# A fused two-layer decoder with 32 routed experts: a place of 96 slots instead of a spare place, other resident experts, more halved loads

**Trace summary.** How to read it: one execution, slowest core, us unless ns; L and a number is a source line. 1 busy time by engine, 2 the same in 40 slices (tenths; PEclk the granted TensorE clock), 3 DMA queues, 4 the chain that set the end, 5 groups by cost and what they waited for, 6 DMA issues and landing times.

```text
span 723.8 us, 9615 instructions
## 1 busy us (share of the span) xinstructions
PE 685.5 (95%) x3422; PEld 336.7 (47%) x3422; DVE 311.6 (43%) x823; ACT 164.4 (23%) x401; POOL 68.7 (9%) x94
## 2 busy tenths in 40 slices
PE   5999999899999999996999999989999999999966
PEld 3477445635444424342345855545544444234512
DVE  2278653654533412222252976456544333122303
ACT  2014442222111201111221054231212321121201
POOL 1046202000000000000010551310000000000000
PEclk9999999999999999997999999999999999999989
DMA  9990574298999999999799308733979999999992
GB/s 349 438 398 2 200 334 175 73 369 324 404 425 422 427 427 426 426 423 421 322 422 429 147 0 360 301 115 118 421 321 405 428 422 428 422 427 422 431 417 107
DMA packets 25041, 241.22 MB, mean 333 GB/s; under 512 B 2784, under 2 KB 3168, under 8 KB 4768
## 3 DMA queue, kind: packets, MB, share of 16 engines
q1 hardware_dynamic: 24992, 240.58, 80.3%
HBM read 239.52 MB, written 1.05 MB: 332 GB/s over the span
## 4 chain that ended last, share of the span: by engine, by line
PE 83%; DMA 9%; DVE 4%; SPq 1%; issue 1%; ACT 1%; DVEq 0%
PE bank L755 26%; PE bank L784 12%; PE bank L630 7%; DMA ring<-experts 7%; PE bank L531 7%; PE bank L727 7%; PE bank L543 6%; PE bank L796 5%; PE bank L557 4%; DMA ring<-w_in 2%; PE bank L769 1%; PE bank L745 1%; PE bank L613 1%; PE bank L584 1%; PE bank L599 1%
## 5 line engine op out<-in xcount | busy, mean ns | idle before, releaser
L755 PE MATMUL bank<-ring,tokens 128*64 128x512 f32 (+1 forms) x704 | 190.9, 607 | 0.0
L1371 DVE TENSOR_SCALAR slot_home<-bank 128x256 fp32r<-128x256 f32 x26 | 11.0, 425 | 199.2 <-PE bank L771 199.2
L784 PE MATMUL bank<-ring,act_turned 128*64 128x512 f32 (+1 forms) x352 | 95.9, 598 | 0.9 <-ACT act_turned L1662 0.9
L755 PE MATMUL bank<-slot,tokens 128*64 128x512 f32 (+1 forms) x192 | 92.0, 620 | 0.0
L755 PEld LDWEIGHTS bank<-ring,tokens 128*64 128x64 f32 (+1 forms) x704 | 52.3, 127 | 72.1 <-issue 72.1
L755 PE MATMUL bank<-gate_up_slot,tokens 128*64 128x512 f32 (+1 forms) x160 | 74.5, 620 | 0.0
L1662 ACT COPY act_turned<-bank 128x256 f32<-128x256 f32 x26 | 9.7, 372 | 274.1 <-PE bank L771 274.1
L727 PE MATMUL bank<-selection,token_parts 128*128 128x256 f32 x448 | 65.8, 292 | 0.0
L727 PEld LDWEIGHTS bank<-selection,token_parts 128*128 128x128 f32 x448 | 56.6, 190 | 18.2 <-issue 18.0
L630 PE MATMUL bank<-area,hT 128*128 128x512 f32 x128 | 59.8, 605 | 0.2
L531 PE MATMUL bank<-ring,hT 128*128 128x512 f32 x128 | 56.1, 595 | 1.2 <-DMA ring<-w_in 1.0
(11 more groups left out here) (278 smaller groups left out, 845.0 us busy)
## 6 DMA issues: line engine op xcount, KB each, us to landing
ring<-experts SPq DMA_DIRECT2D x38, 2048.0 KB, 20.5
ring<-experts SPq DMA_DIRECT2D x56, 1024.0 KB, 19.1
gate_up_slot<-experts SPq DMA_DIRECT2D x10, 2048.0 KB, 22.1
slot<-experts SPq DMA_DIRECT2D x10, 2048.0 KB, 12.4
ring<-w_in SPq DMA_DIRECT2D x16, 1152.0 KB, 16.4
slot<-experts SPq DMA_DIRECT2D x16, 1024.0 KB, 11.4
hT<-experts SPq DMA_DIRECT2D x10, 1024.0 KB, 21.0
area<-w_out SPq DMA_DIRECT2D x2, 4096.0 KB, 29.4
```

The source lines that it names most:

```text
L755: mm = pe.matmul(bank[0][c:c + w, :], xT[:, p.par, k, p.off + c:p.off + c + w], up_w[slot_of(j)][:, k * 2 * FF:(k + 1) * 2 * FF], start=False,
L784: mm = pe.matmul(bank[1 + h][c:c + w, :], ag[:, k, c:c + w], down_w[slot_of(j)][:, k * D + h * 512:k * D + h * 512 + 512], start=(k == 0), ...
L1371: dve.tensor_scalar(home[:, :], bank[2][:, 0:SEQ], 0.0, None, ALU.is_gt).then_inc(home_ok.sem, 1)
```

**Starting point.**

- median of 3 runs: 724.72 us (724.62 to 729.31)
- the profiled execution: 725.97 us, its span 723.8 us
- granted TensorE clock, mean of the span: 0.982
- TensorE (PE) busy: 685.5 us, 95% of the span
- VectorE (DVE) busy: 311.6 us, 43%
- bytes moved: 241.22 MB, mean 333 GB/s
- expert stage of layer 1: from about 137 to 365 us; of layer 2 from about 492 to 718 us

**Computes.**

```python
def _moe(h, router_w, router_b, w_gate_up, b_gate_up, w_down, b_down):
    ...
    logits = t.astype(jnp.float32) @ router_w.astype(jnp.float32) + router_b.astype(jnp.float32)
    top_val, top_idx = lax.top_k(logits, TOP_K)      # TOP_K = 4 of 32
    gates = jax.nn.softmax(top_val, axis=-1)
    ...
    gu = jnp.einsum('nrd,ndf->nrf', xb, w_gate_up[block_e]) + b_gate_up[block_e][:, None, :]
    gate = jnp.minimum(gu[..., :EXPERT_FF], SWIGLU_LIMIT)
    up = jnp.clip(gu[..., EXPERT_FF:], -SWIGLU_LIMIT, SWIGLU_LIMIT)
    act = (up + 1.0) * gate * jax.nn.sigmoid(SWIGLU_ALPHA * gate)
    y = jnp.einsum('nrf,nfd->nrd', act, w_down[block_e]) + b_down[block_e][:, None, :]
    ...
    out = jnp.einsum('tkd,tk->td', y_assign, gates.astype(y.dtype))

def reference(x, ...):
    for l in range(DEPTH):                           # DEPTH = 2
        h = _rms_norm(x, norm1_g[l])
        proj = h @ w_in[l]
        ...                                          # pooling, recurrence, attention -> mix
        x = x + mix @ w_out[l]
        x = x + _moe(_rms_norm(x, norm2_g[l]), router_w[l], router_b[l],
                     w_gate_up[l], b_gate_up[l], w_down[l], b_down[l])
    return x
```

**Modification.**

- The spare place goes; group 8, before of widths 64, 32 and 32 (one of them the spare), has a place of 96 for the fullest of the sorted experts and one of 32. The place of 96 is computed as a tile of 64 and one of 32, with the same weights.
- The six fixed experts are numbers 20 to 25 instead of 0 to 5, and they use ring slots 0 to 5 in order.
- The gate-up refills of ten places (those behind groups 0 to 3) come in two halves, the first after half of the group's products; before it was four places (groups 0 and 1).
- SyncE reads the expert numbers ahead of its wait for the group.
- At the start, the constants come in two parts, and the first row of w_in in three: its q and k columns first.

```diff
@@ -30,7 +30,8 @@
 DN = (FF // P) * D
 SLOT = GU + DN
 RING = 6
-FIXED = 6
+HALVED = 10
...
@@ -38,20 +39,18 @@
 
 G2, RW, RB = 0, 8, 264
 NB = 296
-TWO, FOUR, MIXED = (64, 64), (32, 32, 32, 32), (64, 32, 32)
-LAYOUT = (TWO, TWO, TWO, FOUR, TWO, TWO, TWO, TWO, MIXED, TWO, FOUR, TWO, FOUR)
+TWO, FOUR, WIDE = (64, 64), (32, 32, 32, 32), (96, 32)
+LAYOUT = (TWO, TWO, TWO, FOUR, TWO, TWO, TWO, TWO, WIDE, TWO, FOUR, TWO, FOUR)
 GROUPS, BATCHES = len(LAYOUT), (len(LAYOUT) + 1) // 2
-N = E + 1
-SPARE = sum(len(w) for w in LAYOUT[:LAYOUT.index(MIXED) + 1]) - 1
-SPARE_W = 32
 W_IN_ROWS = (3, 4, 5, 6, 7, 0, 1, 2)
+
+HEAD_C = P + DEPTH * KD
 
 JOBS = 17
 JOB_SLOT = 2
 SORT_STEPS = 12
 ROUTER_STEPS = 15
-SPARE_STEPS = 10
-LIST_STEPS = SPARE_STEPS + 22
+LIST_STEPS = 22
 ATANH_TERMS = 9
 
 
...
@@ -78,20 +72,21 @@
         self.n, self.widths = n, LAYOUT[n]
         s0 = sum(len(w) for w in LAYOUT[:n])
         self.members = range(s0, s0 + len(self.widths))
-        self.tiles = [(s, sum(self.widths[:i]), self.widths[i]) for i, s in enumerate(self.members)]
-        self.alike, self.w, self.e0 = len(set(self.widths)) == 1, self.widths[0], place_of(s0)
+        self.spans = [(s, sum(self.widths[:i]), self.widths[i]) for i, s in enumerate(self.members)]
+        self.tiles = [(s, c + a, min(w - a, 64)) for s, c, w in self.spans for a in range(0, w, 64)]
+        self.alike, self.w, self.e0 = len(set(self.widths)) == 1, self.widths[0], s0
         self.batch, self.first, self.off = n // 2, n % 2 == 0, n % 2 * P
...
...
 
 def slot_of(s):
 
-    return (s - 1) % RING
+    return s % RING
 
 
...
 
-    return 2 if RING <= j < RING + 4 else 1
+    return 2 if RING <= j < RING + HALVED else 1
 
 
...
         xT_dve, xT_act = counter("xT_by_dve", 2 * BATCHES), counter("xT_by_act", 2 * BATCHES)
-        gu_half = counter("gate_up_half_product", 2)
+        gu_half = counter("gate_up_half_product", 4)
...
         def _(sp_):
-            sp_.dma_start(cst[:, :], consts).then_inc(consts_in.sem, 16)
+            sp_.dma_start(cst[:, 0:HEAD_C], consts[:, 0:HEAD_C]).then_inc(head_in.sem, 16)
...
                         sp_.wait_ge(*dn_ps.at(l - 1, 2 * done))
-                    sp_.dma_start(win[:, k, :], one(w_in, l)[:, k * IN_W:k * IN_W + IN_W]).then_inc(win_in[k].sem, 16)
+                    if l == 0 and i == 0:
+                        for cols in (slice(768, 1792), slice(0, 768), slice(1792, IN_W)):
+                            sp_.dma_start(win[:, k, cols], one(w_in, l)[:, k * IN_W + cols.start:k * IN_W + cols.stop]
+                                          ).then_inc(first_qk_in.sem if cols.start == 768 else win_in[k].sem, 16)
+                            if cols.start == 768:
+                                sp_.dma_start(cst[:, HEAD_C:], consts[:, HEAD_C:]).then_inc(consts_in.sem, 16)
+                    else:
+                        sp_.dma_start(win[:, k, :], one(w_in, l)[:, k * IN_W:k * IN_W + IN_W]).then_inc(win_in[k].sem, 16)
...
 
-                    if j == SPARE:
-                        alone(sp_, *list_ok.at(l, SPARE_STEPS))
-                    e = place_of(j)
-                    return e if e < FIXED else sp_.value_load(ids[0:1, e:e + 1], min_val=0, max_val=E - 1)
-
-                def load_up(j):
-                    sp_.dma_start(up_w[slot_of(j)], one(experts, l * E + expert(j))[:, 0:GU]).then_inc(up_in[slot_of(j)].sem, 16)
-
-                def load_up_part(j, c):
+                    return FIXED_AT + j if j < FIXED else sp_.value_load(ids[0:1, j:j + 1], min_val=0, max_val=E - 1)
+
+                def load_up(j, e):
+                    sp_.dma_start(up_w[slot_of(j)], one(experts, l * E + e)[:, 0:GU]).then_inc(up_in[slot_of(j)].sem, 16)
+
+                def load_up_part(j, e, c):
                     n = GU // 2
-                    sp_.dma_start(up_w[slot_of(j)][:, n * c:n * c + n], one(experts, l * E + expert(j))[:, n * c:n * c + n]
+                    sp_.dma_start(up_w[slot_of(j)][:, n * c:n * c + n], one(experts, l * E + e)[:, n * c:n * c + n]
                                   ).then_inc(up_in[slot_of(j)].sem, 16)
 
-                def load_down(j):
-                    sp_.dma_start(down_w[slot_of(j)], one(experts, l * E + expert(j))[:, GU:SLOT]).then_inc(down_in[slot_of(j)].sem, 16)
-
-                load_up(1)
-                load_down(1)
-                load_up(5)
+                def load_down(j, e):
+                    sp_.dma_start(down_w[slot_of(j)], one(experts, l * E + e)[:, GU:SLOT]).then_inc(down_in[slot_of(j)].sem, 16)
+
+                load_up(0, expert(0))
+                load_down(0, expert(0))
+                load_up(4, expert(4))
                 sp_.wait_ge(*proj_ok.at(l, 9))
-                for j in (2, 3, 4):
-                    load_up(j)
-                    load_down(j)
+                for j in (1, 2, 3):
+                    load_up(j, expert(j))
+                    load_down(j, expert(j))
                 sp_.wait_ge(*pool_p.at(l, 9))
                 sp_.dma_start(b_src[0:3 * E, :], one(b_gate_up, l)).then_inc(bsrc_in.sem, 16)
                 sp_.wait_ge(*o_ok.at(l, 4))
-                load_down(0)
+                load_down(5, expert(5))
                 sp_.wait_ge(*st_ps.at(l, 2))
-                load_up(0)
+                load_up(5, expert(5))
                 sp_.wait_ge(*wo_ps.at(l, 12))
                 sp_.dma_start(bdn, one(b_down, l)).then_inc(bdn_in.sem, 16)
                 sp_.wait_ge(*lgT_ps.at(l, 1))
-                load_down(5)
+                load_down(4, expert(4))
 
                 alone(sp_, *sort_ok.at(l, 10))
+                ids_of = {}
                 for g in range(GROUPS):
-                    free_up = [j for j in range(RING, N) if group_of[j - RING].n == g]
-                    free_down = [j for j in range(RING, N) if group_of[j - RING].n == g - 1]
+                    free_up = [j for j in range(RING, E) if group_of[j - RING].n == g]
+                    for j in free_up:
+                        ids_of[j] = expert(j)
+                    free_down = [j for j in range(RING, E) if group_of[j - RING].n == g - 1]
                     in_parts = [j for j in free_up if up_pieces(j) == 2]
                     if in_parts:
                         sp_.wait_ge(*gu_half.at(l, g + 1))
                     for j in in_parts:
-                        load_up_part(j, 0)
+                        load_up_part(j, ids_of[j], 0)
                     if free_up:
                         sp_.wait_ge(*gu_ps.at(l, g + 1))
                     for j in free_up:
                         if j in in_parts:
-                            load_up_part(j, 1)
+                            load_up_part(j, ids_of[j], 1)
                         else:
-                            load_up(j)
+                            load_up(j, ids_of[j])
                     if free_down:
                         sp_.wait_ge(*dn_ps.at(l, 2 * g))
                     for j in free_down:
-                        load_down(j)
+                        load_down(j, ids_of[j])
 
 
...
                 pe.sem_inc(c.sem, 1)
             pe.sem_inc(acc_ps.sem, 1)
-            pe.wait_ge(consts_in.sem, 16)
...
                     pe.wait_ge(*(hT_dve if k // 2 % 2 else hT_act).at(l, k // 4 * 2 + k % 2 + 1))
-                    pe.wait_ge(*win_in[k].at(l, 16))
+                    if l == 0 and i == 0:
+                        pe.wait_ge(first_qk_in.sem, 16)
+                    else:
+                        pe.wait_ge(*win_in[k].at(l, 16))
                     if i == 4:
+                        if not l:
+                            pe.wait_ge(consts_in.sem, 16)
                         pe.wait_ge(*r1_ok.at(l, TT))
                         pe.wait_ge(*hT_dve.at(l, 4))
...
                                 pe.wait_ge(*h_ok.at(l, i + 1))
+                                if l == 0 and i == 0:
+                                    pe.wait_ge(*win_in[k].at(l, 16))
                             mm = pe.matmul(bank[b][:, c * SEQ:c * SEQ + SEQ], win[:, k, c0 + c * P:c0 + c * P + P],
                                            hT[:, k, :], start=(i == 0), stop=(i == KD - 1))
...
                                            stop=(k == KD - 1), skip_group_check=True)
-                        if p.n < 2 and k == KD // 2 - 1:
+                        if p.n < 4 and k == KD // 2 - 1:
                             mm.then_inc(gu_half.sem, 1)
                     mm.then_inc(gu_ps.sem, 1)
...
+                if not l:
+                    dve.wait_ge(consts_in.sem, 16)
                 for t in range(TT):
                     dve.wait_ge(*rstd_ok.at(l, t + 1))
...
                             continue
-                        for s, c, w in gr.tiles:
-                            if s != SPARE:
-                                e = place_of(s)
-                                ins = dve.tensor_tensor(sel_g[:, :, c:c + w], of[:, :, e:e + 1].broadcast_to([P, TT, w]),
```

(81 more changed lines are left out.)

**Outcome.** New time over old: 0.9748, so faster.

The changed kernel takes 707.75 us (median of 4 runs, 706.31 to 709.95) against 724.68 us before (median of 4): ratio 0.9748, 95% interval 0.9721 to 0.9774. The profiled execution took 706.55 us, its span is 704.7 us.

The account below looks back on a forecast made before the run. The prediction took the expert stage as balanced between TensorE and a weight queue at its 427 GB/s ceiling, only the last group losing. 724.7 - 9.3 - 7.3 = 708.1, plus 0.9 for remaining wait: 709.0 us, range 706.0 to 714.5.

Parts of the forecast that it names:

- the last group was the only one to lose: Expert stage: TensorE computes without a gap for twelve of thirteen groups; only the last waits, 6.9 and 6.0 us.
- The clock behind the wait: Last group's gate-up, 9.48 and 8.30 us against 7.05 for a like group: 2.4 and 1.3 us to regain.
- The queue's ceiling: Weight queue in the expert stage: at most 427 GB/s, so one dropped expert of 3.146 MB frees 7.4 us per layer.
- The size of the gain: Expert stages: late weights cost 9.3 us in layer 1 and 7.3 us in layer 2, to be taken off 724.7.
- a remainder: Wait that might stay after the change: 0.9 us allowed on top of 708.1 us.
- the wait would just close: Ahead of the last group: waits of 6.9 and 6.0 us vanish, its four blocks alone needing 19.6 us instead of 25.87.
- The halved refills: Groups 2 and 3: fill some gap behind the first groups; nothing behind a full queue, but a microsecond or more of margin.
- TensorE's own work: Mixed group: unchanged, as the place of 96 is a 64 and a 32 tile, keeping three tiles.
- No gain at the start: Program start: q and k columns come about 2 us earlier, but bytes ahead of the awaited third row stay the same.
- The way to the other side: Behind the last group: an overflowing expert runs a job, 20 us each; one per layer gives about 749 us; slower: 0.07.

**Why the prediction was right in its sum, and where steps were off.**

**The main cause.** The kernel went from 724.68 to 707.75 us because each layer streams one expert (3.146 MB) less ahead of its last group, on a weight queue that in the kernel before ran full, at about 427 GB/s, from the fifth group to the last. TensorE had waited 12.9 us in the two layers for the last group's weights, and waits 0.9 us now, of which 0.06 us for weights. What shows it is the load put back: with the weights of one place loaded twice, everything else of the change kept but the further halved refills, the kernel took 724.67 us, as long as the kernel before beside it (725.08 us; ratio 0.9999, interval 0.9975 to 1.0023), while without that second load it took 708.29 us.

**That the last group was the only one to lose** held. From the gate-up of group 10, two groups ahead of the last, to the last group's it took 38.00 and 36.94 us before and 31.74 and 31.45 us after. Ahead of it the groups of two or four like tiles follow each other every 15.3 to 15.4 us in both kernels, from the third to the last before the mixed one; they never waited for weights, and a mean busy share of 95% for TensorE hid the one place where it stood.

**The clock behind the wait** was priced rightly. The prediction took 2.4 and 1.3 us off for the last gate-up, which took 9.48 and 8.30 us instead of 7.05; it takes 7.00 us in both layers now, so 2.48 and 1.30 us came back. In the kernel before, the granted clock between 320 and 360 us averaged 0.87, and 1.00 after the change; with the second load of place 20 it was 0.91 again. The Trainium skill, "TensorE: Matmul & The Clock Gate", Part 1, says that the array's clock is throttled by default and released by activity; the trace agrees, in that the low stretch follows the wait and goes with it. So a wait of 6 to 7 us cost 7 to 9.

**The queue's ceiling.** The prediction took 427 GB/s as the most that the queue moves, so 7.4 us for an expert. The stretches of 18 us and more in which the queue ran full lie between 421 and 431 GB/s. The Trainium skill, "DMA: Bandwidth & Descriptors", section "Where 436 GB/s comes from", puts the fabric's ceiling at 435.2 GB/s; the trace agrees, its 427 GB/s lying 2% below.

**The size of the gain** was a little high: the prediction had 9.3 + 7.3 = 16.6 us less 0.9 for a remainder, 15.7 in all, and the expert stages gave 15.5 us. The waits for weights of 6.9 and 6.0 us closed, but 0.84 us in layer 1 and 0.6 us in layer 2 are left in which TensorE waits for nothing in the trace, where its code reads the number of jobs. The time came out at 707.75 and not at the predicted 709.0 us, but the changed kernel's own runs spread from 706.31 to 709.95 us with their granted clock, so that difference explains nothing. Nor is the whole drop of 16.9 us the change's: what the medians have above the stages' 15.5 us is 0.4 us at the start and otherwise, as far as these runs show, luck with the clock. The fastest runs of both kernels, 722.06 us at a mean clock of 0.987 and 706.31 us at 0.999, differ by 15.75 us.

**That the wait would just close** was right, but partly by luck. The prediction let the last group's four blocks need 19.6 us behind their last issue, which came 11.4 us behind the start of group 10's gate-up (layer 1); TensorE is ready for them at 30.5 us. They needed 21.8 us in the changed kernel, 2.1 more. But SyncE, which now reads the expert numbers ahead of its wait, made the last issue at 8.8 us, 2.6 sooner, so they landed at 30.5 us, 0.06 us behind TensorE: the two shifts cancel. There was no "microsecond or more of margin". No run drops the load and leaves the reading of numbers where it was; an estimate from these rows is that 0.6 to 2.7 us of wait would have stayed in layer 1, as the first of the four issues moved by 0.6 us only and the last by 2.6.

**The halved refills** were said to give a microsecond or more of margin and otherwise nothing. As margin they give nothing measurable: with four halved places instead of ten the changed kernel took 708.29 us, intervals overlapping, and its last group started at the same distance (31.64 and 31.45 us). The queue now runs dry ahead of the last refills (350 GB/s between 300 and 320 us), and those can't be issued before group 10 has read its slots, whatever was gained earlier. The prediction also said that behind a full queue they bring nothing. That missed that a gain made in the early hole can pass through the full queue behind it: in the kernel before, with ten halved places and nothing else changed, the rate in the hole rose from 323 to 386 GB/s and the kernel took 721.41 us beside 725.08, 3.3 us less by the ratio (0.9955, interval 0.9933 to 0.9978). There the queue stayed full up to the last group and layer 1 kept 2.56 us of the gain; in the changed kernel it runs dry first, and the gain is lost.

**TensorE's own work** stayed, as predicted: 3422 matmuls in both. The place of 96, computed as a tile of 64 and one of 32, left the mixed group's gate-up at 15.88 us in both kernels, where a group of two tiles of 64 takes 7.02 us.

**No gain at the start** held as the bytes had it: the first row of w_in, its q and k columns loaded first, is begun at 9.58 us instead of 11.27, and yet the third row begins at 19.05 us against 19.42, 0.4 us sooner, since the bytes ahead of it are the same. TensorE waits 1.6 us for that row now, where it waited 1.0 before, and 0.45 us for the second.

**The way to the other side** was real, and its price was wrong. The prediction said that without the spare place an expert could overflow, and that a job, an extra pass for it behind the last group, costs 20 us. With experts 0 to 5 resident again, nothing else changed, a job did run, in layer 2 only, and the kernel took 744.5 us (one run), 36.7 us more. The estimate counted gather, gate-up and down, and left out the chain of small steps between them, a down product at a granted clock of 0.53 (996 ns a matmul, 6.6 us in all), and the loop: 8.1 us pass ahead of the last additions while VectorE steps through 16 job numbers with nothing to do. That the changed kernel has no job rests on which experts are resident for these data; the profile before could not tell. Whether the place of 96 is needed too wasn't tried.

**Left open:** why the halves in the kernel before gave 2.56 us in layer 1's stage and only 0.17 us in layer 2's; and what the reading of expert numbers ahead of the wait is worth by itself. It was in all kernels without the spare place that ran.

**What to carry to other kernels.**

Where a full queue feeds an engine that seems busy throughout, look at the last consumer: its distance to the one a step earlier, against the same distance elsewhere, is the debt. Here 7.4 us of queue time dropped ahead of it closed waits of 6.9 and 6.0 us and no more, as the queue then ran dry. Then check what the dropped work was insurance for; here the spare place held the overflow of one expert, and without the right residents its absence cost 36.7 us, twice the gain. Before you move issues earlier, see whether the queue stays full from there to the consumer: here they gave 3.3 us where it did and nothing measurable where it ran dry, and even where it did, one of two layers kept only 0.17 us.

**What the runs showed of the hardware.**

TensorE's granted clock dipped within a busy stage, and not in each execution: from 89 to 94 us, behind sixteen products of one column each and a wait of 1.3 us for VectorE, it was 0.66 in the kernel before and 0.71 in the changed one with four halved places, but 1.00 in the changed kernel and in the one with residents 0 to 5, which run the same instructions there. Such a dip costs 1.0 to 1.3 us: from the six transposes behind the wait to the next product of w_out it took 4.12 us in the kernel before, 3.83 with four halved places and 2.79 in the changed kernel. The time of a run goes with its mean clock: 722.1 us at 0.987 and 727.5 at 0.981 for the kernel before.
